# A hybrid attention layer on one core: a new beginning, first attention unit and end, and products of a cleared operand before the data land

## What was changed

The forget logits lose their panel: their 8 weight columns are a small array of their own, high part and low part side by side in one operand, so two products per block give all three. The first three panels (q, k and v of the first head) are computed together, lower halves first, each in its own bank; x comes in five chunks, the first slab in two pieces on another queue. Ahead of all that TensorE multiplies a cleared operand 17 times. VectorE and ScalarE take over the squares of GpSimd, and the first two attention units get an order of their own. The mean is folded into the root's activation. The banks of the per-layer embedding are swapped, and its gate uses banks 4 and 5. At the end h is transposed by TensorE in 12 pieces, scaled from the banks by ScalarE and VectorE in turn, and stored with tokens as rows; the last block is handled in two halves of tokens. The core of the diff:

```diff
+HEAD = 3
+HEAD_SLABS = [2 * t for t in range(HEAD)] + [2 * t + 1 for t in range(HEAD)]
+HEAD_BANKS = (2, 3, 0)
+X_CHUNKS = ((0, 2), (2, 2), (4, 4), (8, 4), (12, 4))
...
+WF_STEP = 24
+WF_LOW = 32
+WF_COLS = WF_STEP * (KB - 1) + P
...
+Y_ROWS = ((0, 0, P), (P, 0, P), (TOK - P, P - (TOK - 2 * P), TOK - 2 * P))
+Y_BLOCKS = 4
+Y_PIECES = tuple((rows, group) for group in range(KB // Y_BLOCKS) for rows in range(len(Y_ROWS)))
+Y_BANKS = (0, 1, 2, 3, 7, 4 + T_GATE % 2, 4 + (T_GATE + KB - 1) % 2)
...
+        def wf_part(low):
+            first = WF_LOW * low
+            pieces = wf[:, first:first + WF_STEP * (KB - 1) + HEADS]
+            return bass.AP(tensor=pieces.tensor, offset=pieces.offset, ap=[pieces.ap[0], [WF_STEP, KB], [1, HEADS]])
...
-            load_slab(w[0], 0)
-            load_x(0)
-            load_x(1)
+            for c in range(3):
+                load_x(c)
             load_slab(w[1], 1)
-            load_x(2)
-            load_x(3)
             load_slab(w[2], 2)
+            for c in range(3, len(X_CHUNKS)):
+                load_x(c)
             load_slab(w[3], 3)
...
+            for n, (rows, group) in enumerate(Y_PIECES):
+                first, at, count = Y_ROWS[rows]
+                cols = slice(group * Y_BLOCKS * P, (group + 1) * Y_BLOCKS * P)
+                sp.wait_ge(s_scaled[n % 2], by_engine(n + 1, n % 2))
+                sp.dma_start(io["y"][first + P - count if at else first:first + P, cols], y_piece(n, False)).then_inc(s_stored, 16)
+            sp.wait_ge(s_stored, 16 * len(Y_PIECES))
...
+            def head_step(t, k, slot):
+                out = banks[:, HEAD_BANKS[t], 0:TOK]
+                ws, xs = slice(k % SLAB_KB * P, (k % SLAB_KB + 1) * P), slice(k * TOK, (k + 1) * TOK)
                 nc.tensor.matmul(out, w_hi[:, slot, ws], x_hi[:, xs], start=k == 0, stop=False)
                 nc.tensor.matmul(out, w_hi[:, slot, ws], x_lo[:, xs], start=False, stop=False)
-                mm = nc.tensor.matmul(out, w_lo[:, slot, ws], x_hi[:, xs], start=False, stop=k == KB - 1)
-                if kk == SLAB_KB - 1:
+                return nc.tensor.matmul(out, w_lo[:, slot, ws], x_hi[:, xs], start=False, stop=k == KB - 1)
+            def forget_step(k):
+                out, ws, xs = banks[:, FORGET, 0:TOK], slice(k * WF_STEP, k * WF_STEP + P), slice(k * TOK, (k + 1) * TOK)
+                nc.tensor.matmul(out, wf[:, ws], x_hi[:, xs], start=k == 0, stop=False)
+                nc.tensor.matmul(out, wf[:, ws], x_lo[:, xs], start=False, stop=k == KB - 1)
+            pe.wait_ge(s_idle, 1)
+            for cols in (512,) * 13 + (256,) * 4:
+                nc.tensor.matmul(banks[:, TURNED, 0:cols], blk(m_lo, 8, 2)[:, 0:P], blk(m_lo, 8, 2)[:, 0:cols], start=True, stop=True)
+            pe.wait_ge(s_wf_lo, 1)
+            for half in range(2):
+                for t in range(HEAD):
+                    s = half * HEAD + t
+                    for k in range(half * SLAB_KB, (half + 1) * SLAB_KB):
+                        if t == 0:
+                            pe.wait_ge(s_xlo, k + 1)
+                            forget_step(k)
+                        if s == 0 and k == 0:
+                            pe.wait_ge(s_first_lo, 1)
+                        elif k % SLAB_KB == (SLAB_KB // 2 if s == 0 else 0):
+                            pe.wait_ge(s_wlo, s + 1)
+                        mm = head_step(t, k, s % SLOTS)
                     mm.then_inc(s_mul, 1)
-            mix_in(Panel(T_UNIT), between=lambda: token_sums(0, 1))
-            mix_in(Panel(T_UNIT + 1), bank_read=True)
-            mix_in(Panel(T_UNIT + 2), bank_read=True)
+                    if s == HEAD + 1:
+                        pe.wait_ge(s_const, 3)
+                        token_sums(0, 1)
             unit(Panel(T_UNIT + 3), Unit(0, 0))
...
+                if s == 1:
+                    pe.wait_ge(s_acc, T_PLE)
                 after(pe, s_pread, s - 1)
                 for n in range(4):
-                    out = banks[:, 4 * (s % 2) + n, 0:TOK]
+                    out = banks[:, 4 * (1 - s % 2) + n, 0:TOK]
...
+            pe.wait_ge(s_pread, 3)
+            gate(Panel(T_GATE), between=lambda: token_sums(2, 1 + 2 * KB))
...
-            token_sums(3, 1 + 3 * KB)
+            def turn_piece(n):
+                rows, group = Y_PIECES[n]
+                first = Y_ROWS[rows][0]
+                for j in range(Y_BLOCKS):
+                    block = group * Y_BLOCKS + j
+                    src = h[:, block * TOK + first:block * TOK + first + P]
+                    tr = nc.tensor.transpose(banks[:, Y_BANKS[n % len(Y_BANKS)], j * P:(j + 1) * P], src, ident[:, :])
+                tr.then_inc(s_turned_y, 1)
+            ready_pieces = len(Y_BANKS) - 1
+            pe.wait_ge(s_hg, KB - 1)
+            for n in range(ready_pieces):
+                turn_piece(n)
...
+            pe.wait_ge(s_ssq, 3 * KB)
+            for part in range(2):
+                pe.wait_ge(s_gated[3], part + 1)
+            for rows, (first, at, count) in enumerate(Y_ROWS):
+                out = banks[:, SUMS, rows:rows + 1]
+                nc.tensor.matmul(out, ssq[:, first:first + P], ones[:, 0:1], start=True, stop=False)
+                mm = nc.tensor.matmul(out, sq[:, first:first + P], ones[:, 0:1], start=False, stop=True)
+            mm.then_inc(s_sum, 1)
...
+            for n in range(ready_pieces, len(Y_PIECES)):
+                if n == len(Y_BANKS) - 1:
+                    pe.wait_ge(s_gated[0], 2)
+                if n >= len(Y_BANKS):
+                    done = n - len(Y_BANKS)
+                    pe.wait_ge(s_scaled[done % 2], by_engine(done + 1, done % 2))
+                if Y_PIECES[n][1] == KB // Y_BLOCKS - 1:
+                    pe.wait_ge(s_hg, KB)
+                turn_piece(n)
...
-                act.wait_ge(s_mean, n)
-                nc.scalar.activation(mean[:, :], mean[:, :], ACT.Sqrt).then_inc(s_root, 1)
+                act.wait_ge(s_sum, n)
+                nc.scalar.activation(mean[:, :], banks[:, SUMS, 0:TOK], ACT.Sqrt, bias=eps[:, :], scale=1.0 / D_MODEL).then_inc(s_root, 1)
...
+            act.dma_start(wf_raw[:, :], io["w_forget"]).then_inc(s_wf, 16)
+            quarter_cols = SLAB // 2
+            act.dma_start(w_raw[:, 0, 0:quarter_cols], io["w_slabs"][0][:, 0:quarter_cols]).then_inc(s_first, 16)
+            act.dma_start(w_raw[:, 0, quarter_cols:SLAB], io["w_slabs"][0][:, quarter_cols:SLAB]).then_inc(s_slab[0], 16)
             act.dma_start(b_f[:, :], io["b_f"]).then_inc(s_forget, 16)
             act.dma_start(logf[:, 0:PAST], io["logf_cache_t"]).then_inc(s_forget, 16)
+            act.wait_ge(s_const, 3)
+            ready_root()
+            act.wait_ge(s_wf, 16)
+            act.wait_ge(s_zero, 2)
+            nc.scalar.activation(wf_part(0), wf_blocks, ACT.Copy).then_inc(s_wf_hi, 1)
             act.wait_ge(s_small, 16)
+            for c, (first, blocks) in enumerate(X_CHUNKS):
+                act.wait_ge(s_x[c], 16)
+                for n in range(first, first + blocks):
+                    nc.scalar.activation(blk(x_hi, n), blk(h, n), ACT.Copy, scale=gain(MIX, n)).then_inc(s_xhi, 1)
+                if c == 0:
+                    act.wait_ge(s_first, 16)
+                    nc.scalar.activation(w_hi[:, 0, 0:quarter_cols], w_raw[:, 0, 0:quarter_cols], ACT.Copy).then_inc(s_first_hi, 1)
+                elif c == 1:
+                    act.wait_ge(s_slab[0], 16)
+                    nc.scalar.activation(w_hi[:, 0, quarter_cols:SLAB], w_raw[:, 0, quarter_cols:SLAB], ACT.Copy).then_inc(s_whi, 1)
+                elif c == 2:
+                    split_slab(1)
+                    split_slab(2)
+            split_slab(3)
...
+            square(0)
+            square(1)
+            split_slab(4)
+            square(2)
+            square(3)
+            split_slab(5)
...
+            ready_root()
             split_weights(Panel(T_FF + 2))
             root(2)
...
+            for part in range(2):
+                act.wait_ge(s_gated[0], part + 1)
+                nc.scalar.activation(token_half(tm(1), part), token_half(tm(0), part), ACT.Sigmoid).then_inc(s_gated[1], 1)
             ready_root()
-            root(4)
-            for n, (first, blocks, ready) in enumerate(Y_CHUNKS):
-                act.wait_ge(s_y[ready], sum(c[2] == ready for c in Y_CHUNKS[:n + 1]))
-                cols = slice(first * TOK, (first + blocks) * TOK)
-                act.dma_start(io["y_t"][:, cols], h[:, cols]).then_inc(s_out, 16)
-            act.wait_ge(s_out, 16 * (3 + len(Y_CHUNKS)))
+            act.wait_ge(s_sum, 4)
+            nc.scalar.activation(mean[:, 0:len(Y_ROWS)], banks[:, SUMS, 0:len(Y_ROWS)], ACT.Sqrt, bias=eps[:, :],
+                                 scale=1.0 / D_MODEL).then_inc(s_row_root, 1)
+            act.wait_ge(s_gated[3], 2)
+            nc.scalar.activation(blk(h, KB - 1), blk(h, KB - 1), ACT.Copy, scale=gain(FINAL, KB - 1)).then_inc(s_hg, 1)
```

(176 more changed lines are left out.)

110 lines of the change are left out of this document (57 added, 53 removed).

## What the kernel has to compute

```python
D_MODEL, SEQ, DEC_SEQ, PAST_LEN, D_FF = 2048, 256, 64, 128, 8192

def mix_inputs(h, g_mix, w_in, b_f):
    n = rmsnorm(h, g_mix)
    u = n @ w_in
    qa, ka, va, qb, kb, vb, fl, ga, gb = jnp.split(u, SPLITS, axis=-1)
    logf = jax.nn.log_sigmoid(fl.astype(jnp.float32) + b_f.astype(jnp.float32))
...
def finish_layer(h, oa, ob, ga, gb, ple, w_a_proj, w_b_proj, w_o, g_mlp, w_up, w_down,
                 g_ple, w_ple_gate, w_ple_proj):
    ya = oa.reshape(oa.shape[:2] + (W_A,)) @ w_a_proj
    yb = ob.reshape(ob.shape[:2] + (W_B,)) @ w_b_proj
    m = jax.nn.sigmoid(ga) * ya + jax.nn.sigmoid(gb) * yb
    h = h + m @ w_o
    a = rmsnorm(h, g_mlp) @ w_up
    h = h + jnp.square(jax.nn.relu(a)) @ w_down
    gate = jax.nn.sigmoid(rmsnorm(h, g_ple) @ w_ple_gate)
    return h + (ple.astype(h.dtype) @ w_ple_proj) * gate
...
    y_prompt = rmsnorm(hp, g_final)
    y_sample = rmsnorm(hs, g_final)
```

## Where the time went without the edit

| what | us |
|---|---|
| time, median of 3 | 1919.04 |
| the profiled execution's time, and its span | 1919.11, 1917.3 |
| TensorE busy in the span | 1877.7 (98%) |
| VectorE, ScalarE, GpSimd busy | 902.6, 714.2, 210.4 |
| one step of the panels, in the chain that ended last | 0.15 |
| end of TensorE's last panel in that chain | 1898.24 |
| TensorE's wait for w_lo, first panels of the MLP | 1.1 |
| TensorE's wait for h, per-layer embedding | 0.7 |

### Profiler output for the unedited kernel

One profiled execution on the slowest core, in us unless ns is written; L12 is line 12 of the kernel. 1 busy time (PEld: TensorE's weight loads), 2 busy tenths in 40 slices (PEclk: granted clock), 3 DMA queues, 4 the chain that ended last, 5 costly groups with the idle time before them and its releaser, 6 DMA issues.

```text
span 1917.3 us, 34966 instructions
## 1 busy us (share of the span) xinstructions
PE 1877.7 (98%) x12824; PEld 1873.2 (98%) x12824; DVE 902.6 (47%) x1113; ACT 714.2 (37%) x891; POOL 210.4 (11%) x287
## 2 busy tenths in 40 slices
PE   6999999999999999999999999999999999999996
PEld 5999999999999999999999999999999999999996
DVE  7444444444444444555444344443443444555455
ACT  5433333343333333333333333333333333333553
POOL 1111111110000000221000010000100001122123
PEclk9999999999999999999999999999999999999998
DMA  6544444445454444444444444444444444444442
GB/s 229 180 160 161 160 160 160 160 146 206 142 159 145 145 150 146 145 150 157 146 156 147 145 152 146 159 146 143 153 144 159 146 141 153 146 146 146 154 143 87
DMA packets 94146, 293.35 MB, mean 153 GB/s; under 512 B 13040, under 2 KB 26376, under 8 KB 93960
## 3 DMA queue, kind: packets, MB, share of 16 engines
q1 hardware_dynamic: 75312, 274.27, 43.8%
q10 hardware_dynamic: 18808, 18.72, 3.0%
HBM read 285.06 MB, written 9.46 MB: 154 GB/s over the span
## 4 chain that ended last, share of the span: by engine, by line
PE 96%; DVE 2%; issue 1%; ACT 0%; DMA 0%; DVEq 0%; POOL 0%; SPq 0%; POOLq 0%; ACTq 0%
PE banks L324 31%; PE banks L325 31%; PE banks L326 31%; DVE w_lo L773 1%; DVE x_lo L791 1%; PE banks L346 0%; PE banks L349 0%; PE banks L347 0%; DMA h<-in_x_t 0%; PE banks L474 0%; PE banks L475 0%; PE banks L476 0%; PE banks L375 0%; DVE rstd L785 0%; DVE h L248 0%
## 5 line engine op out<-in xcount | busy, mean ns | idle before, releaser
L500 ACT ACTIVATE w_hi<-w_raw 128x1024 fp32r<-128x1024 f32 x518 | 547.5, 1060 | 1019.4 <-PE banks L326 1007.8
L324 PE MATMUL banks<-x_hi,w_hi 128*128 128x320 f32 x2560 | 796.1, 311 | 2.6 <-DVE tmp L855 1.6
L326 PE MATMUL banks<-x_hi,w_lo 128*128 128x320 f32 x2560 | 791.1, 309 | 0.0
L325 PE MATMUL banks<-x_lo,w_hi 128*128 128x320 f32 x2560 | 790.9, 309 | 0.0
L773 DVE TENSOR_TENSOR w_lo<-w_raw,w_hi 128x1024 fp32r<-128x1024 f32 x518 | 615.5, 1223 | 32.5 <-ACT w_hi L500 32.5
L324 PEld LDWEIGHTS banks<-x_hi,w_hi 128*128 128x128 f32 x2560 | 480.7, 188 | 3.5 <-DVE tmp L855 1.8
L325 PEld LDWEIGHTS banks<-x_lo,w_hi 128*128 128x128 f32 x2560 | 480.8, 188 | 0.2
L326 PEld LDWEIGHTS banks<-x_hi,w_lo 128*128 128x128 f32 x2560 | 480.6, 188 | 0.0
L324 PE MATMUL banks<-o_hi,w_hi 128*128 128x320 f32 x1280 | 395.6, 309 | 0.0
L325 PE MATMUL banks<-o_lo,w_hi 128*128 128x320 f32 x1280 | 395.5, 309 | 0.0
L326 PE MATMUL banks<-o_hi,w_lo 128*128 128x320 f32 x1280 | 395.5, 309 | 0.0
(11 more groups left out here) (130 smaller groups left out, 956.6 us busy)
## 6 DMA issues: line engine op xcount, KB each, us to landing
w_raw<-in_w_slabs SPq DMA_DIRECT2D x518, 512.0 KB, 4.0
h<-in_x_t SPq DMA_DIRECT2D x4, 640.0 KB, 7.3
out_kv_t<-k_t ACTq DMA_DIRECT2D x16, 160.0 KB, 3.6
out_kv_t<-v_t ACTq DMA_DIRECT2D x16, 160.0 KB, 4.4
h<-in_x_t ACTq DMA_DIRECT2D x1, 2560.0 KB, 10.2
f_keys<-f_rows ACTq DMA_DIRECT2D x8, 224.0 KB, 3.2
out_y_t<-h ACTq DMA_DIRECT2D x2, 640.0 KB
bias_rows<-in_rel_rows ACTq DMA_DIRECT2D x1, 1024.0 KB
```

Of the source, the lines that this page charges most:

```text
L324: nc.tensor.matmul(out, w_hi[:, slot, ws], hi[:, xs], start=k == lo_k, stop=False)
L325: nc.tensor.matmul(out, w_hi[:, slot, ws], lo[:, xs], start=False, stop=False)
L326: mm = nc.tensor.matmul(out, w_lo[:, slot, ws], hi[:, xs], start=False, stop=k == hi_k)
L500: nc.scalar.activation(w_hi[:, slot, :], w_raw[:, slot, :], ACT.Copy).then_inc(s_whi, 1)
```

## On the chip

| what | before | after |
|---|---|---|
| time, median | 1918.87 | 1896.38 |
| span of the profiled execution | 1917.3 | 1894.6 |
| first product that counts | 15.64 | 7.39 |
| attention of the first head, its second score product | 57.74 | 41.70 |
| end of the last panel | 1898.24 | 1878.14 |

A forecast was written before the change was run, and what follows sets the result against it. The prediction took TensorE to bound the kernel and summed 9.0 + 2 + 2.35 + 6.4 + 3.5 = 23.3 us off 1919.04, so 1896 us, range 1889 to 1903 us.

The forecast's parts named there:

- the start: Kernel's beginning: the first product, at 15.6 us behind x_lo, was to come at 6.6 us; 9.0 us gained.
- the slow stretch: TensorE's first five microseconds, with 16 products against 34 in the next five, would fall before the data; about 2 us gained.
- the tail: Behind the last panel, 19.0 us before: last block in halves, end at about +15.5 us; 3.5 us gained.
- the five waits: TensorE's waits for token sum, first evacuation, embedding copies, w_lo and h: all gone, no new one; 6.4 us gained.
- Fewer products: Forget logits: 32 products in place of 48, at 0.147 us each; 2.35 us gained.
- The way to slower: Attention: VectorE loses its lead, sixteen units wait 2 us each, tail stays 19 us; about 1928 us, chance of slower 0.01.

## Review

### Why the prediction was right, and where it was not

The prediction was 1896 us, by a sum of 23.3 us; measured were 1896.38 us, 22.5 us less than before. That the total fits so closely is in part luck, as errors cancelled: the start, the slow stretch and the tail gave 0.7, 0.4 and 0.9 us less than forecast, while the five waits gave more than their 6.4 us, because each also empties TensorE's pipeline. At the wait of 1.6 us, for example, products start at 34.26, 36.13 and 36.39 us where three stand 0.15 us apart otherwise: 1.84 us are lost, about 0.27 us more than the wait. Five times that is an estimate of 1.3 us, and 8.3 + 1.6 + 2.35 + 6.4 + 1.3 + 2.6 = 22.6 us.

**The main cause.** 16.0 of the 22.7 us by which the span shrank come from the beginning, up to the first head's attention (57.74 us before, 41.70 us after). It was VectorE's chain, not TensorE's rate, that set the beginning of the kernel before: the low parts of x and of the weights, the sum of squares, the inverse root. Raising TensorE's rate alone, with 50 cleared products added to the kernel before, left the time at 1918.92 us. The largest tested part of it is GpSimd's squaring beside VectorE. With those squares put back alone, the changed kernel took 1904.28 us, 7.9 us more; a w_lo of 0.7 us then took 2.8 us, and two x_lo of 1.0 us together took 5.7 us. The rows of the kernel before (start, length, engine, line, what) show the same: the first x_lo ran from 12.4 us to 15.5 us, GpSimd's addition ended at 15.2 us and the first product came at 15.6 us.

```profile
9.22 3.23 DVE L773 TENSOR_TENSOR w_lo<-w_raw,w_hi 128x1024 fp32r<-128x1024 f32 x1 [8.34 <-ACT w_hi L500]
11.45 3.75 POOL L1061 TENSOR_TENSOR ple_part<-ple_part 128x1280 f32<-128x1280 f32 x1
12.37 3.17 DVE L791 SCALAR_TENSOR_TENSOR x_lo<-h,gains,x_hi 128x320 fp32r<-128x320 f32 x1
15.64 0.61 PE L406 MATMUL banks<-x_hi,w_hi 128*128 128x320 f32 x1 [15.64 <-DVE x_lo L791]
```

The Trainium skill says in "SBUF — State Buffer", section "Who interferes with whom", that a VectorE instruction with two SBUF inputs contends with a GpSimd instruction that reads SBUF, and that the port pair they share is an exclusive lock. The trace agrees: x_lo and w_lo have two such inputs, and x_lo ends 0.34 us behind GpSimd's addition here; with the squares put back the last slowed x_lo ends 0.35 us and the slowed w_lo 0.55 us behind one of GpSimd's instructions, where undisturbed they take 0.5 and 0.7 us.

**It is not a gain by itself.** With only those squares taken off GpSimd, the kernel before took 1917.79 us, 1.2 us less, within the interval (ratio 0.9985 to 1.0004). TensorE then started at 10.9 us and not at 15.6, but stood 2.0 us for w_lo and 3.1 us for the sum of squares, and ran 17 or so products at the lower clock. So the squares are worth 7.9 us only together with the rest of the change; that the new order (three panels in banks of their own, the sum behind the fifth slab) is the part that lets an early start last is the likely reading, but no run took that order out alone. The prediction added its terms as if each stood alone.

**The start**, the first product that counts, was forecast at 6.6 us, a gain of 9.0 us; it came at 7.39 us, a gain of 8.3 us. The products of the forget logits start there; the first of the slab waits until 8.16 us for its low part. The first x_lo only began at 6.43 us, as x landed at about 5.8 us.

**The slow stretch** is TensorE's first products, which run at half rate; moving it ahead of the data was forecast to gain about 2 us. The size is near, since the changed kernel without the cleared products took 1897.98 us, 1.6 us more, but the reason given failed. TensorE's first products do run at half rate (from 15.64 to about 20.2 us in the kernel before, from 7.46 to about 11.6 us without the cleared ones), and the cleared products do take that upon them. But in the kernel before that stretch cost nothing: with 50 cleared products added alone it took 1918.92 us, ratio 1.0, its first panel fast and then waiting 0.9 us for x_lo. The step took the 16 products in 5 us of the kernel before for a loss there, without asking whether VectorE could have fed more. The cleared products pay only where VectorE is ahead, as in the changed kernel.

**Fewer products** for the forget logits, 32 in place of 48, forecast as 2.35 us: 16 products of 0.147 us are gone from the trace. What that is worth alone was not tried, nor what the order of the loads and the separate banks are worth.

**The waits** inside the kernel before (token sum, first evacuation, w_lo, h and the copies of the embedding), forecast as 6.4 us, all gone and no new one: right but for 0.3 us, for the first slab's low part at 8.16 us. The 3.1 us of them that lie in the middle were worth 4.1 us between the two traces, near the 3.9 us that they make with 0.27 us each for the emptied pipeline; with the middle put back as before the kernel took 1900.22 us, 3.8 us more.

**The tail**, from the last panel to the end, was forecast to gain 3.5 us and gained 2.6 us. Two errors worked against each other. The price of a transpose, 0.22 us, was misread: the row (0.22 us, x2) covers two instructions, so 0.11 us each, and they are products of the attention (128x64) and no transposes. 24 transposes took 2.78 us, 0.12 us each, so the sums came at +2.9 us and the inverse root at +4.9 us, not at +5.3 and +7.1. (The 20 behind the root took 4.1 us, 0.20 us each, near the forecast price, but because TensorE then ran at its lower clock.) TensorE also stood 0.9 us at the root until the first scaling freed a bank. And the stores were taken to end 3 us behind the last scaling, as in the kernel before; they ended 5.85 us behind it. The same 2.62 MB go out in both kernels, at 328 GB/s in the last 8 us before and at 303 GB/s between 1885 and 1893 us after; before, the scaling took 7.3 us and some 1.8 MB had left when it ended, while now it is done within 5.7 us and only some 1.2 MB have left by then (both summed up from stretches of half a microsecond). With three of the twelve stores moved to another queue the kernel took 1896.12 us, no clear change, so it is the transfers. In the stretches in which the DMA engines were fully busy they moved 384 to 422 GB/s before (rows of 2.5 to 5 KB) and 201 to 393 GB/s after (rows of 2 KB). That the rows are the reason is not shown.

**The way to slower** that the prediction named, VectorE losing its lead in the attention, did not happen: TensorE has no wait between 8.2 us and 1878 us. The 1928 us named for it was also added up wrongly: sixteen waits of 2 us on top of 1896 give 1928, and a tail that stays at 19 us adds the forecast 3.5 us, so 1931 us.

### What to carry to other kernels

Where two engines are both near their limit, a slow stretch of one is a loss only if the other could have fed it: ask in each stretch which chain ends last before adding up terms. Before pricing an instruction from a row, look at how many instructions the row covers. Elementwise work put on GpSimd to relieve VectorE can stop VectorE; look at the length of the same VectorE instruction with and without GpSimd beside it. Products of a cleared operand are worth adding only once the data come early enough that TensorE is the engine that limits.

### What the runs showed of the hardware

- VectorE stands still beside GpSimd rather than sharing: 0.69 us became 2.76 us for the same 128x512 subtraction, and it ended 0.55 us behind GpSimd's instruction, so nearly all of its own length came after that.
- Zeros bring TensorE's rate up: after 17 or 50 products of a cleared operand the first real products are 147 ns apart (320 columns, the level of 2.4 GHz) and not 267 ns (1.2 GHz). An idle time of 0.5 us behind them did not lower it.
- The granted clock in the rows reads 1.00 in the first slow stretch (16 products in 5 us, before), but 0.54 to 0.57 in later slow ones behind waits of 1.7 to 3.1 us. At a kernel's beginning the spacing of the products tells the rate, not that column.
- The granted clock stood at 1.00 through the first 24 transposes behind the last panel (0.116 us each), fell just before 1884 us, behind 0.9 us of idle time, and came back to 1.00 at about 1887.3 us, although TensorE had run nothing but transposes since 1883.89 us (0.21 us apart at the lower clock). Some of the stretches:

```profile
1884.00:1885.00 1.00, 1.00 (x6) 1.00 (x6) 0.97 (x2) 0.97 (x2) 0.00 (x0) 0.50 0.29 109
1886.00:1887.00 1.00, 1.00 (x7) 1.00 (x6) 0.29 (x2) 0.57 (x1) 0.00 (x0) 0.50 0.95 209
1887.00:1888.00 1.00, 0.95 (x7) 0.71 (x5) 0.50 (x2) 0.45 (x1) 0.00 (x0) 0.83 0.99 373
1888.00:1889.00 1.00, 0.00 (x0) 0.00 (x0) 0.75 (x1) 0.24 (x1) 0.00 (x0) 1.00 0.53 162
```

The Trainium skill says in "TensorE: Matmul & The Clock Gate", section "Part 4: PE-mode transpose", that transposes do not count as activity the way products do and that the full clock does not engage for them. These rows do not agree with it: the full clock came back while only transposes ran. What made it fall, the idle time or the small products ahead of it, is not shown.
